# A hybrid encoder trunk on eight cores: raw own queries, column halves of the array, tokens-stationary values, stacked rotary keys, and work moved between the engines

## The chip, the cores and the metric

One Trainium2 chip, eight cores. Every core computes the output rows of its own 64 tokens and needs no other core; the time is that of the slowest core, in microseconds (us). All data is float32; where a product is written as several passes, the operands are split by hand into a high part (rounded to fp32r) and a low part (the rest).

## What is computed

The input has 512 tokens of 1024 numbers; a token stands on a grid of 8 rows by 64 columns. Two layers follow, each a mixer and a SwiGLU feed-forward with residuals, and a last RMS norm:

```
h = h + even_mixer(rmsnorm(h))      # layer 0
h = h + swiglu(rmsnorm(h))
h = h + odd_mixer(rmsnorm(h))       # layer 1
h = h + swiglu(rmsnorm(h))
y = rmsnorm(h)
swiglu(h) = (silu(h @ w_gate) * (h @ w_up)) @ w_down        # 1024 -> 2816 -> 1024
```

The even mixer has eight heads A (latent attention: queries from a normed rank of 256, keys and values from a normed rank of 128, a rotary key of 32 shared by the heads) and eight heads B (rotary on 64, three dilated windows whose softmaxes are joined, here as one softmax with the logarithm of a count added to the scores). The odd mixer has 16 heads over a window of 8 grid rows by 16 grid columns with a learned bias for each head.

## The kernel before, in words

A core owns 8 grid columns, that is NQ = 64 tokens. The odd mixer needs a window of 23 columns, W = 184 tokens, so layer 0 is computed for 184 tokens (keys and values of its mixer for all 512), and the feed-forward of layer 1 for 64 alone. The own tokens come first in every tile.

**The order of the work** is a list of 212 slots (`_slots`). A slot holds one chunk of weights (128 rows by up to 1024 columns, up to 512 KB) or nothing. Each engine's program walks the same slots and does, at fixed lags behind a chunk, what it has to do for it: `past(s)` is the chunk of the slot before, `tile_at(s, lag)` the score tile of layer 0, `pair_at(s, lag)` the pair of heads of layer 1. Engines wait for each other by semaphores alone, and each goes strictly in its own order.

Phases of the list: `ckv`, `kpe`, `cq` (the latent rank, rotary key and query rank), `vB` (B values), `vA`, `A` and `B` (the parts of four pairs of heads each), `eo` (output projection), `u0` (44 chunks: two gate, two up, for 11 pairs of hidden tiles), `d0` (22), `c` (24: key, query and value of eight pairs), `oo` (8), `u1` (44), `d1` (22).

**Weights** come through SP's DMA queue, in order, into named places (`_places`, `PLACE`): NEAR, TOP, EARLY, MIDDLE, LATE, RING1, RING2, LAST. A place is free for the next chunk when VectorE has split the old one, or TensorE has used it. Regions laid over other tiles open later: EARLY after layer 0's head outputs, LATE after the second residual norm, RING1 and RING2 after the last chunk of `c`. 

**Splits.** Most chunks are split ahead of use: ScalarE copies the high part (`split` in its program, L855), VectorE subtracts it from the raw weights (L1120), for some chunks of `c` GpSimd does. `_split_slot` says in which slot; from `u0` on there is a ring of four split chunks.

**Products.** `product` (L512 to L514) takes three fp32r passes, high by high, high by low, low by high. `pair_product` (L519, L520) does the same for 184 tokens with weights stationary in two: one pass over the high and the low tokens side by side, 368 columns, and one of 184. Plain fp32 matmuls on unsplit data take two records each. `own_product` (L661, L662) does the 64 own tokens: they are stationary, 64 columns wide, and two matmuls write the lower and the upper 64 partitions of one bank, so each takes one half of the array's columns.

**Layer 0's attention.** Per pair of heads three score tiles of 128 rows by 512 keys (`scores`, L566 and L570): the first head's 128 queries, 56 of the first with 64 of the second, 128 of the second. VectorE takes the minimum (L1136, L1140), ScalarE the exponent with its sum (L881), VectorE the reciprocal (L1145), GpSimd multiplies (`normalise`, L1462), TensorE transposes (L578), ScalarE and VectorE copy, and `outputs` (L596) multiplies with the values of both heads: 128 columns of values by 376 columns of probabilities, of which each head keeps its half. B keys and queries are turned by a copy of swapped partitions on ScalarE and a product with a table on GpSimd (L1517, L1520). The tables tBk and tBq are multiplied by the norm on GpSimd right after the first norm (L1490, L1492).

**Norms.** The squares of x are made by ScalarE and VectorE, four each, and added by GpSimd and VectorE (L1484, L1318); `first_norm` sums them over partitions (L535). `residual_norm` does so for the two later norms (L543), with additions on GpSimd (L1471). Roots are on ScalarE (L871), reciprocals on VectorE (L1129).

**The start of u0.** VectorE adds the output projection to the residual (L1211), ScalarE makes the high part of x times gain (L855), VectorE the low part (L1224), tile by tile; the first chunk waits for each.

**A quad of u0** (four chunks): ScalarE copies the low halves out of PSUM, VectorE adds them to the gates (L1233) and multiplies by the norm (L1235), ScalarE takes silu (L926), GpSimd multiplies by the norm again (L1526), VectorE adds up (L1242), GpSimd multiplies both (L1531), ScalarE and VectorE make the high and low hidden tiles (L855, L1120), which `d0` reads.

**Layer 1's attention.** Per pair: key, query and value chunks (`use`, phase `c`), all three with the weights stationary; values come out as dimensions by tokens and are transposed (L611), the probabilities too (L618), 92 keys at a time; scores L602, outputs L630.

**The end.** ScalarE and VectorE scale half the rows each, SP stores four pieces (L502).

## Time and profile before

| what | us |
|---|---|
| runs | 502.53, 510.86, 513.39; median 510.86 |
| profiled execution | 503.33 |
| its span on the slowest core (7) | 501.4 |
| spans of the other cores | 495.8 to 498.4 |
| TensorE busy | 459.6 (92% of the span) |
| VectorE, ScalarE, GpSimd busy | 277.8, 228.7, 129.1 |
| DMA | 106.60 MB, mean 213 GB/s |

The profiled execution is one run, and all rows below come from core 7 of it. A matmul's duration in the rows holds its latency, about 0.2 us more than the distance to the next one. Busy shares of TensorE therefore look fuller than they are; what counts is how many records go into a stretch. "L519" is line 519 of the kernel before.

### The profile page before, as it was taken

The page shows a single profiled execution, that of the slowest core. Times are in us where ns is not written, and L with a number is a line of the kernel's source. Part 1 is how long each engine was busy: PE and PEld are TensorE (multiplying, and loading weights), DVE is VectorE, ACT ScalarE, POOL GpSimd, SP SyncE. Part 2 cuts the span into 40 slices and gives each one's busy share as a digit, 9 for nine tenths or more (in the row PEclk, how much of TensorE's full clock was granted, in tenths as well). Part 3 has the DMA queues.
Part 4 walks back from the last instruction along what each step waited for, and adds up shares of the span by engine and source line. Part 5 has one row for each costly group of instructions (what it writes and reads, how often), then busy time and mean ns, then how long its engine had stood idle before and what let it go on. Part 6 is the DMA issues. An engine that isn't in the chain of part 4 may idle for free.

```text
span 501.4 us, 7127 instructions; the slowest of 8 cores (495.8 to 501.4 us)
## 1 busy us (share of the span) xinstructions
PE 459.6 (92%) x2638; PEld 365.5 (73%) x2638; DVE 277.8 (55%) x432; ACT 228.7 (46%) x409; POOL 129.1 (26%) x99
## 2 busy tenths in 40 slices
PE   0898999899999979999999996999989999899995
PEld 0676877677667868999989886999979996333431
DVE  2678456455444166676887686566488984211200
ACT  3522555565553165646554653554566562311201
POOL 2442103231433111333366432000423340000000
PEclk9998999999999997999999998999999999899999
DMA  8973222120143649999877667976699967999990
GB/s 201 324 213 102 69 80 73 43 63 1 42 145 109 210 162 308 328 345 324 277 211 225 198 212 222 285 242 220 192 286 332 351 243 213 311 343 352 302 324 21
DMA packets 33601, 106.60 MB, mean 213 GB/s; under 512 B 3936, under 2 KB 5728, under 8 KB 33568
## 3 DMA queue, kind: packets, MB, share of 16 engines
q1 hardware_dynamic: 32832, 104.85, 65.6%
q10 hardware_dynamic: 736, 1.31, 0.8%
q8 instruction: 21, 0.34, 0.3%
q14 instruction: 12, 0.10, 0.1%
HBM read 105.88 MB, written 0.26 MB: 212 GB/s over the span
## 4 chain that ended last, share of the span: by engine, by line
PE 59%; DVE 16%; issue 11%; ACT 5%; POOL 5%; DMA 2%; SPq 1%; DVEq 0%; ACTq 0%; POOLq 0%
PE ps L661 12%; PE ps L519 12%; PE ps L520 5%; DVE w_lo L1120 4%; PE ps L596 4%; PE ps L730 4%; PE ps L512 3%; PE ps L514 3%; PE ps L513 3%; PE ps L566 3%; DMA x_all<-in_xT 2%; POOL hid L1531 2%; PE ps L570 2%; PE ps L578 2%; PE ps L720 2%
## 5 line engine op out<-in xcount | busy, mean ns | idle before, releaser
L519 PE MATMUL ps<-xb,w_hi 128*128 128x368 f32 (+1 forms) x272 | 82.1, 371 | 6.9 <-DVE xb L1224 3.4
L519 PE MATMUL ps<-xb,wf_hi 128*128 128x368 f32 (+1 forms) x272 | 77.4, 358 | 0.5 <-DVE xb L1224 0.5
L520 PE MATMUL ps<-xb,w_lo 128*128 128x184 f32 (+1 forms) x272 | 67.5, 248 | 0.0
L520 PE MATMUL ps<-xb,wf_lo 128*128 128x184 f32 (+1 forms) x272 | 66.3, 244 | 0.0
L519 PEld LDWEIGHTS ps<-xb,w_hi 128*128 128x128 f32 x272 | 52.5, 193 | 11.8 <-DVE w_lo L1120 7.2
L520 PEld LDWEIGHTS ps<-xb,w_lo 128*128 128x128 f32 x272 | 53.4, 196 | 0.0
L520 PEld LDWEIGHTS ps<-xb,wf_lo 128*128 128x128 f32 x272 | 52.0, 191 | 0.0
L519 PEld LDWEIGHTS ps<-xb,wf_hi 128*128 128x128 f32 x272 | 51.3, 188 | 0.7 <-DVE xb L1224 0.7
L1120 DVE TENSOR_TENSOR w_lo<-w_raw,w_hi 128x512 fp32r<-128x512 f32 (+2 forms) x36 | 34.2, 957 | 20.5 <-ACT w_hi L855 20.3
L1462 POOL TENSOR_TENSOR p<-p,small 128x512 f32<-128x512 f32 x24 | 25.7, 1078 | 47.2 <-DVE small L1145 47.2
L1120 DVE TENSOR_TENSOR w_lo<-w_early,w_hi 128x1024 fp32r<-128x1024 f32 x22 | 26.8, 1222 | 18.8 <-ACT w_hi L855 18.7
L512 PE MATMUL ps<-xn_hi,w_hi 128*128 128x512 f32 (+1 forms) x48 | 22.5, 468 | 12.8 <-DVE xn_lo L1307 12.8
L1526 POOL TENSOR_TENSOR gated<-gated,rms_b 128x368 f32<-128x368 f32 x11 | 19.2, 1749 | 56.2 <-ACT gated L926 56.2
L855 ACT ACTIVATE w_hi<-w_raw 128x512 fp32r<-128x512 f32 (+2 forms) x37 | 27.1, 739 | 14.2 <-PE ps L514 6.0
L1120 DVE TENSOR_TENSOR wf_lo<-w_early,wf_hi 128x1024 fp32r<-128x1024 f32 x21 | 31.0, 1482 | 4.1 <-ACT wf_hi L855 4.1
L519 PE MATMUL ps<-h,wf_hi 128*128 128x368 f32 x80 | 24.7, 377 | 4.1 <-DVE h L1120 3.9
L519 PE MATMUL ps<-h,w_hi 128*128 128x368 f32 x96 | 27.8, 360 | 0.6 <-DVE w_lo L1120 0.3
L855 ACT ACTIVATE wf_hi<-w_early 128x1024 fp32r<-128x1024 f32 x24 | 25.0, 1048 | 6.1 <-PE ps L520 6.1
L855 ACT ACTIVATE w_hi<-w_early 128x1024 fp32r<-128x1024 f32 x24 | 24.9, 1047 | 1.0 <-PE ps L520 1.0
L1531 POOL TENSOR_TENSOR hid<-hid,gated 128x368 f32<-128x368 f32 x11 | 21.0, 1913 | 11.3 <-DVE hid L1242 11.3
L520 PE MATMUL ps<-h,w_lo 128*128 128x184 f32 x96 | 23.8, 248 | 0.0
L730 PEld LDWEIGHTS ps<-o,w_raw 128*128 128x128 f32 x128 | 20.1, 190 | 4.1 <-issue 4.1
(267 smaller groups left out, 1054.3 us busy)
## 6 DMA issues: line engine op xcount, KB each, us to landing
w_early<-in_w_u SPq DMA_DIRECT2D x36, 512.0 KB, 12.4
w_early<-in_w_d SPq DMA_DIRECT2D x23, 512.0 KB, 5.3
w_raw<-in_w_u SPq DMA_DIRECT2D x19, 512.0 KB, 5.4
w_early<-in_w_c SPq DMA_DIRECT2D x12, 512.0 KB, 6.3
w_raw<-in_w_d SPq DMA_DIRECT2D x10, 512.0 KB, 4.8
w_late<-in_w_u SPq DMA_DIRECT2D x10, 512.0 KB, 18.2
w_raw<-in_w_B SPq DMA_DIRECT2D x16, 256.0 KB, 2.7
w_raw<-in_w_eo SPq DMA_DIRECT2D x8, 512.0 KB, 5.7
```

Source lines behind the costliest of these rows:

```text
L512: mm(dst, lhs[0], rhs[0], start=first, stop=False, **kw)
L513: mm(dst, lhs[0], rhs[1], start=False, stop=False, **kw)
L519: mm(halves(dst[:, 0:2 * n], n), lhs[0], pair, start=first, stop=False, skip_group_check=True)
L520: return mm(dst[:, 0:n], lhs[1], pair[:, 0, :], start=False, stop=final, skip_group_check=True)
L596: last = mm(ps[:, OB, 0:PTW], v[:, k, pair * P:(pair + 1) * P], pt[:, g % 2, k, :], start=(k == 0), stop=(k == 3))
L661: mm(ps[0:NQ, bank, 0:n], lhs, w[:, 0:n], start=first, stop=final)
L730: last = mm(ps[:, m // 2, (m % 2) * W:(m % 2 + 1) * W], raw_tile(c, j), o[:, k, :], start=(k == 0 and m % 2 == 0), stop=(k == 7), skip_gro ...
L855: return nc.scalar.activation(out, in_, ACT.Copy, scale=scale)
L1120: return tt(out, full, high.bitcast(F32), sub)
L1462: tt(pu, pu, rden[:, t:t + 1].to_broadcast([P, n]), mul).then_inc(norm_done, 1)
L1526: tt(gated[:], gated[:], twice(rms_b[:]), mul).then_inc(srms_done, 1)
L1531: tt(hid[:], hid[:], gated[:], mul).then_inc(hid_done, 1)
```

## The change

1. **Own queries raw.** The query chunks of layer 1 aren't split any more. `own_scaled` on GpSimd makes x times gain for the 64 own tokens (`xo`); the tokens are stationary, 64 columns, the raw weights move, 128 columns; even and odd k go to the two halves of the array. ScalarE copies the result (`query_rows`), and one matmul with `pair_sum` adds the two halves and turns them (`turn_queries`), VectorE scales.
2. **Values tokens-stationary.** The eight value chunks are a phase `cv` of their own ahead of the keys and queries, by k: chunk `cv` k needs row block k of all eight raw chunks (`values_raw`), so its first split waits for all eight landings, and their places come free together. Tokens 0 to 119 take three passes of 512, the last 64 tokens' high and low parts stand side by side and take two. A matmul with a column of the identity (`norm_column`) gives the norm by token. No value transposes are left; keys are taken as 120 and 64.
3. **Column halves.** `outputs` and `outputs_c` do each head by itself, 64 columns wide, in two halves of the array; the middle score tile of A does its two heads so.
4. **Stacked rotary keys.** `kpe`'s high and low weights are 128 stationary columns; two passes of 512 per k instead of three; ScalarE and VectorE add the two halves.
5. **VectorE for GpSimd**: the normalisation of layer 0 (a tensor_scalar in `denominators`), both products of a quad (`gate_scaled`, and in `up`), all splits. The squares of x are all on ScalarE, their sum all on VectorE, one after another. The squares of the first residual are summed by TensorE in PSUM. The tables tBk and tBq are multiplied after `vB` 5.
6. **First three chunks of u0 together** (`first_chunks`), k outermost, with the norm's matmuls between; their splits stand one to two slots sooner, in a second ring whose place (`second_ring`) is free sooner; PSUM banks by `feed_bank`.
7. **Order.** the chunks A 2 and A 3 stand one B chunk later; `eo` 0 takes tiles 2 and 3 last, and the last two of `eo` 6 go to `eo` 7; key copies of A stand before the copies of transposed tiles; the late places open one slot sooner, and seven of the nine without the wait for the norm.
8. **Ends.** The gains' transfer goes to ScalarE's queue, the constants behind it; ScalarE stores half of the result.

Core of the diff:

```
+    s += [("cv", k) for k in range(KT)] + [("c", i) for i in range(16)]
+    s += [("oo", i) for i in range(6)] + [None, ("oo", 6), ("oo", 7)]
...
             def outputs(g):
                 for k in range(4):
-                    last = mm(ps[:, OB, 0:PTW], v[:, k, pair * P:(pair + 1) * P], pt[:, g % 2, k, :], start=(k == 0), stop=(k == 3))
+                    for hd, a in ((0, 0), (1, OFF1)):
+                        last = mm(ps[hd * HD:(hd + 1) * HD, OB, a:a + W], v[:, k, pair * P + hd * HD:pair * P + (hd + 1) * HD],
+                                  pt[:, g % 2, k, a:a + W], start=(k == 0), stop=(k == 3))
...
+            def turn_queries(q):
+                pe.wait_ge(q_rows_done, q + 1)
+                mm(ps[:, TURNED_Q, 0:NQ], q_rows, pair_sum[:, 0:NQ], start=True, stop=True).then_inc(q_turned, 1)
...
+            def first_chunks(c):
+                pe.wait_ge(w_lo_ready, SPLIT_NO[c + TOGETHER - 1] + 1)
+                for k in range(KT):
+                    pe.wait_ge(xb_low, k + 1)
+                    for n in range(TOGETHER):
+                        last = pair_product(ps[:, feed_bank(n), :], tile(c + n, k), xb0[:, k, :, :], k == 0, k == KT - 1)
...
+                    if k % 2 == 1:
+                        for a in range(2):
+                            last = mm(ps[:, 5, 0:W], ones, sq_b[:, k // 2, a * W:(a + 1) * W], ...)
...
                 elif phase == "kpe":
                     for k in range(KT):
-                        last = product(ps[0:2 * ROPE, 1, :], tile(c, k, 2 * ROPE), xn(k, 0, S), k == 0, k == KT - 1)
+                        mm(ps[:, 1, :], kw[:, k, :, :], xn_hi[:, k, :], start=(k == 0), stop=False)
+                        last = mm(ps[:, 1, :], kw[:, k, :, :], xn_lo[:, k, :], start=False, stop=(k == KT - 1))
...
+                elif phase == "cv":
+                    for g in range(2):
+                        product(ps[0:V1, V_BANK + g, :], (xb[:, i, 0, 0:V1], xb[:, i, 1, NQ:W]), (hi[:, w], lo[:, w]), i == 0, i == KT - 1)
+                        both = xb[:, i, :, :].rearrange("p z n -> p (z n)")[:, V1:W + NQ]
+                        mm(ps[:, V_BANK + 2 + g, :], both, hi[:, w], start=(i == 0), stop=False)
+                        last = mm(ps[:, V_BANK + 2 + g, :], both, lo[:, w], start=False, stop=(i == KT - 1))
...
+                        for k in range(KT):
+                            h0 = k % 2 * NQ
+                            last = mm(ps[h0:h0 + NQ, Q_BANK, 0:P], xo[:, k, :], raw_tile(c, k), start=(k < 2), stop=(k >= KT - 2))
...
             def denominators(t):
+                if t < NT:
+                    nc.vector.tensor_scalar_mul(p[:, t % 4, :], p[:, t % 4, :], rden[:, t:t + 1]).then_inc(norm_done, 1)
+            def gate_scaled(q):
+                tt(gated[:], gated[:], twice(rms_b[:]), mul).then_inc(srms_done, 1)
             def up(q):
+                tt(hid[:], hid[:], gated[:], mul).then_inc(hid_done, 1)
```

## Rows read from the trace of the kernel before

**Rows 1.** Busy time by stage: us, then busy us (instructions), clock, DMA share, GB/s

```profile
core 7: us, PE busy (x) PEld busy (x) DVE busy (x) ACT busy (x) POOL busy (x), PEclk, DMA share, GB/s
11.40:69.70 58.30, 53.61 (x228) 41.90 (x229) 38.96 (x46) 26.19 (x42) 16.69 (x12) 0.97 0.56 165
69.70:183.80 114.10, 111.14 (x526) 83.14 (x524) 53.28 (x121) 54.61 (x121) 32.93 (x32) 1.00 0.29 94
183.80:201.00 17.20, 13.80 (x70) 12.80 (x70) 12.25 (x18) 11.66 (x21) 3.57 (x4) 0.80 0.83 259
201.00:298.40 97.40, 93.78 (x643) 89.81 (x641) 71.18 (x77) 54.74 (x79) 43.73 (x25) 1.00 0.82 267
298.40:313.50 15.10, 11.05 (x64) 10.61 (x65) 10.06 (x11) 6.24 (x8) 3.67 (x2) 0.89 0.71 213
355.10:418.20 63.10, 59.91 (x450) 57.96 (x449) 52.33 (x101) 38.05 (x82) 21.46 (x15) 1.00 0.83 276
```

**Rows 2.** The chain of waits in order of time: start, us, engine and line

```profile
34.83 5.94 DVE w_lo L1120 x3
...
42.09 1.36 PE ps L826 x2
...
91.60 2.53 PE ps L596 x8
...
110.36 1.72 PE ps L566 x4
```

**Rows 3.** Busy time of shorter stretches: values, one pair, its query chunk, the tail

```profile
50.85:64.91 14.06, 14.06 (x61) 11.30 (x60) 5.03 (x9) 6.86 (x11) 2.02 (x2) 1.00 0.24 62
397.73:405.65 7.92, 7.70 (x58) 7.45 (x59) 7.09 (x14) 4.75 (x12) 2.93 (x2) 1.00 0.87 339
405.94:407.87 1.93, 1.93 (x19) 1.93 (x18) 1.83 (x5) 0.00 (x0) 0.00 (x0) 1.00 0.41 127
...
420.00:487.00 67.00, 65.20 (x334) 25.25 (x334) 11.12 (x24) 11.53 (x20) 0.49 (x1) 0.97 0.99 323
```

**Rows 4.** Timeline of GpSimd near 36 us: start, us, operation

```profile
36.48 2.37 POOL L1490 TENSOR_TENSOR tBk<-tBk,rms 128x1024 f32<-128x1024 f32 x1
```

**Rows 5.** Timeline within a quad of u0

```profile
240.17 1.22 DVE L1120 TENSOR_TENSOR w_lo<-w_early,w_hi 128x1024 fp32r<-128x1024 f32 x1
240.42 1.79 POOL L1526 TENSOR_TENSOR gated<-gated,rms_b 128x368 f32<-128x368 f32 x1 [4.40 <-ACT gated L926]
...
241.33 1.98 DVE L1120 TENSOR_TENSOR wf_lo<-w_raw,wf_hi 128x1024 fp32r<-128x1024 f32 x1
...
242.63 0.36 PE L519 MATMUL ps<-xb,w_hi 128*128 128x368 f32 x1
...
242.91 0.36 PE L519 MATMUL ps<-xb,w_hi 128*128 128x368 f32 x1
```

**Rows 6.** Timeline of TensorE in u1: own tokens in two column halves

```profile
445.23 0.59 PE L661 MATMUL ps<-w_early,xP 128*64 128x512 f32 x1
445.24 0.59 PE L662 MATMUL ps<-w_early,xP 128*64 128x512 f32 x1
445.66 0.59 PE L661 MATMUL ps<-w_early,xP 128*64 128x512 f32 x1
```

**Rows 7.** Timeline of TensorE in the output projection oo: one chunk, two transposes, the next chunk

```profile
420.45 0.64 PE L661 MATMUL ps<-w_late,oP 128*64 128x512 f32 x1
...
421.46 0.42 PE L611 MATMUL ps<-cst,vT 128*92 128x128 f32 x2
421.81 0.64 PE L661 MATMUL ps<-w_late,oP 128*64 128x512 f32 x1
```

**Rows 8.** The page's costliest groups: the normalisation, busy us, mean ns, idle before

```profile
L1462 POOL TENSOR_TENSOR p<-p,small 128x512 f32<-128x512 f32 x24 | 25.7, 1078 | 47.2 <-DVE small L1145 47.2
```

**Rows 9.** Timeline of TensorE in d0: the wait for the last hidden pair

```profile
308.52 0.44 PE L519 MATMUL ps<-h,wf_hi 128*128 128x368 f32 x1 [3.92 <-DVE h L1120]
```

**Rows 10.** Timeline of the end: issue of the four result transfers

```profile
497.10 2.40 SPq L502 DMA_DIRECT2D out_y<-rows  x4
```

More of the change, by code:

```diff
@@ L131, in _places @@
 def _places():
-    free = [(OPENS[region], region, n) for region in CHUNKS_IN for n in range(CHUNKS_IN[region])]
+    free = [(OPENS[region] + (2 if region == LATE and n < 2 else 0), region, n)
+            for region in CHUNKS_IN for n in range(CHUNKS_IN[region])]
     for c in range(max(EO0, U0 - CHUNKS_IN[NEAR]), U0):
@@ L136, in _places @@
     for c in range(U0, len(CHUNKS)):
-        first = min(range(len(free)), key=lambda k: free[k])
+        if CHUNKS[c][0] == "cv":
+            first = [(region, n) for _, region, n in free].index((EARLY, CHUNKS[c][1]))
+        else:
+            first = min(range(len(free)), key=lambda k: free[k])
         _, region, n = free[first]
@@ L169, in raw_before @@
     return None
-def by_pool(c):
-    return CC0 <= c < OO0 and (c - CC0) % 3 == 1
-LO_COUNT = {}
-_k = [0, 0]
-for _c in SPLIT:
-    _k[by_pool(_c)] += 1
-    LO_COUNT[_c] = _k[by_pool(_c)]
+LOADS = list(range(len(CHUNKS)))
+_cv, _kq = CHUNK["cv", 0], CHUNK["c", 0]
+LOADS[_cv:_kq + 5] = [*range(_kq, _kq + 5), *range(_cv, _kq)]
 LANDINGS = []
@@ L245, in build @@
         row_sum, row_scale = small[:, 101:102], small[:, 102:103]
+        rcol_c = small[:, 96:98]
         front = ExitStack()
@@ L498, in _ @@
                     sp.dma_start(x[:], xT[:, :, 0:W]).then_inc(res_landed, 16)
-            for a, done in ((0, fin_act), (S // 2, fin_dve)):
-                sp.wait_ge(done, 1)
-                for hd in range(2):
-                    sp.dma_start(out[:, hd * S + a:hd * S + a + S // 2], rows[hd * NQ:(hd + 1) * NQ, a:a + S // 2]
-                                 ).then_inc(stored, 16)
+            sp.wait_ge(fin_dve, 1)
+            for hd in range(2):
+                sp.dma_start(out[:, hd * S + S // 2:(hd + 1) * S], rows[hd * NQ:(hd + 1) * NQ, S // 2:S]).then_inc(stored, 16)
             sp.wait_ge(stored, 64)
@@ L563, in scores @@
                     pe.wait_ge(kpe_act, 1)
[L564 to L566 removed]
+                    if r == 1:
+                        mm(dst[0:HD], qA[0:QA, buf, P:P + HD], kA[0:QA, buf, 0, :], start=True, stop=True)
+                        last = mm(dst[HD:P], qA[0:QA, buf, 5 * HD:6 * HD], kA[0:QA, buf, 1, :], start=True, stop=True)
+                    else:
+                        hd, a = ((0, 0), None, (1, 3 * P - 8))[r]
+                        last = mm(dst, qA[0:QA, buf, a:a + P], kA[0:QA, buf, hd, :], start=True, stop=True)
                 else:
@@ L627, in outputs_c @@
                     pe.wait_ge(oP_dve, q)
-                for k in range(2):
-                    c = slice(k * P, (k + 1) * P)
-                    last = mm(ps[:, OB, 0:P], vC[0:KC, q % 2, c], ptC[0:KC, q % 2, c], start=(k == 0), stop=(k == 1))
+                else:
+                    pe.wait_ge(vC_act, 3)
+                    pe.wait_ge(vC_dve, 3)
+                g, r = divmod(q, 4)
+                for plane, rows, a in ((g, slice(0, V1), 0), (2 + g, slice(0, HD), P)):
+                    for hd in range(2):
+                        h = slice(hd * HD, (hd + 1) * HD)
+                        last = mm(ps[h, OB, h], vC[rows, plane, r * P + hd * HD:r * P + (hd + 1) * HD],
+                                  ptC[rows, q % 2, a + hd * HD:a + (hd + 1) * HD], start=(a == 0), stop=(a == P))
                 last.then_inc(pv_done, 1)
@@ L977, in own_rows @@
                 act.wait_ge(chunk_used, after_chunk("oo", 7))
-                copy(rows[0:NQ, :], ps[0:NQ, K_BANK, :]).then_inc(half_act, 1)
-            act.dma_start(cst[:, 0:2 * P + NQ], consts).then_inc(cst_landed, 16)
+                copy(rows[0:NQ, :], ps[0:NQ, OO_BANK, :]).then_inc(half_act, 1)
+            act.dma_start(gain[:], gains).then_inc(gain_landed, 16)
             split(0)
@@ L1111, in _ @@
             copy(rows[:, 0:S // 2], rows[:, 0:S // 2], row_scale).then_inc(fin_act, 1)
+            act.wait_ge(fin_act, 1)
+            for hd in range(2):
+                act.dma_start(out[:, hd * S:hd * S + S // 2], rows[hd * NQ:(hd + 1) * NQ, 0:S // 2]).then_inc(stored, 16)
         @block.vector
@@ L1513, in _ @@
                     nc.gpsimd.memset(qB[:], 0.0).then_inc(zero_done, 1)
+                    tt(tBk[:], tBk[:], twice(rms[:]), mul).then_inc(tab_done, 1)
+                    tt(tBq[:], tBq[:], twice(rms[:, 0:W]), mul).then_inc(tab_done, 1)
                 if phase == "B" and i % 4 == 1:
```

484 lines of the change are left out of this document (271 added, 213 removed).

## Prediction

> **What bounds the kernel now.** Read the table by stage first [rows 1]. From 69.7 to 183.8 us TensorE is busy 111.14 of 114.10 us, no other engine is over 83% busy in any stage (VectorE, 52.33 of 63.10 from 355.1), and the DMA share there is 0.83 at most. So TensorE bounds nearly all of it, and two things can shorten the time: fewer TensorE microseconds, and no waits of TensorE. The same table shows where it waits: 183.8 to 201 (13.80 busy of 17.20, clock 0.80), 298.4 to 313.5 (11.05 of 15.10, clock 0.89), and 201 to 298.4, where the busy share looks full but 97.40 us go for 643 matmul records. Second, the chain of waits [rows 2] for what stands between two pieces of TensorE work and for the length of whole groups. Third, the timeline where the chain names VectorE or GpSimd.
>
> The sum is made against the profiled execution, 503.33 us (span 501.4). The three runs shown are 502.53, 510.86 and 513.39, so it lies 7.5 us under their median, at the fast end.
>
> **Front (11.4 to 69.7).** The rotary keys take 8 x 2 instead of 8 x 3 matmuls of 512 columns; 60 such records took 14.06 us [rows 3], 0.234 each, so 8 fewer are -1.9. The gains' transfer leaves SP's queue ahead of x, and the 160 KB of constants go behind: -0.5 (between 0 and -1). The squares go to ScalarE alone and the seven additions to VectorE, without GpSimd; seven at some 0.7 end near 25.5, before TensorE reaches the norm, which saves its wait there: -1.1. Then the chain has VectorE alone: three weight splits 5.94 us from 34.83, and the next matmul of a sum at 42.09 [rows 2]. In that stretch GpSimd multiplied tBk (2.37 us) [rows 4]; a split of 512 columns costs about 0.6 elsewhere. That multiplication (and tBq's) now stands after the sixth value chunk. The three splits become 1.9 and the idle of about 2.7 us ahead of 42.09 goes, with the half clock that followed it (some 1.9 us): -4.6. Moved, the two still cost VectorE 3 to 4 us of blocked splits among vB 6 and A 0, where TensorE is about 3 us behind: +1 (0 to +3). The added ScalarE copy and VectorE add for the low key rows lie beside the norms, 0. Front: -7 (-3 to -9).
>
> The Trainium skill, "SBUF — State Buffer", section "SBUF: two separate sides", says that VectorE with two SBUF inputs and GpSimd take one port pair in turn, each for a whole instruction. The trace agrees: beside GpSimd a split of 1024 columns took 1.98, alone 1.22 [rows 5].
>
> **Attention and its output (69.7 to 183.8).** Outputs of a pair of heads: four matmuls of 128 columns of weights by 376 moving, 2.53 us a group [rows 2], become eight of 64 by 184 in two column halves of the array. In the own feed-forward such halves start 0.01 us apart and a pair takes 0.42 per record [rows 6]: full overlap. Then a group is 2.53 x 184/376 = 1.24: -1.29 x 8 = -10.3. If the halves don't overlap it stays 2.5. The middle score tile of an A pair, 1.72 [rows 2], becomes 0.86: -0.86 x 4 = -3.4 (or 0). I take full overlap for both, since the only halves in the trace overlap fully.
>
> Each change between whole array and halves costs: in the output projection a chunk took 1.01 (420.45 to 421.46) and the two transposes after it 0.35 [rows 7], where an undisturbed chunk takes 0.86 (two pairs of 0.43, [rows 6]) and two transposes of 92 columns, by their share of a pair, about 0.2. So some 0.25 a round trip; 12 of them: +3 (0 to +5). The Trainium skill, "TensorEngine Tiling (Array Packing)", "Key Properties", says that changing the tiling mode drains TensorE; it speaks against this change, and the rows show it small.
>
> The normalisation leaves GpSimd (24 x 1.078 [rows 8]) for VectorE at 0.3 to 0.75 each; VectorE is busy 53.28 of 114.10 [rows 1], with 24 x 0.7 it is 70 of about 100. But exponent, reciprocal, product and next minimum now form one loop of about 2.7 us a tile, and slots with 2.5 us of TensorE work exist: +3 (0 to +8). The later B splits and the earlier key copy remove the wait near 87, the new order of the first output chunk most of the one near 148: -1.9. At the end the o copies wait for no late split and two products fill their wait: -1.7. Sum -11 (+4 to -18).
>
> **First feed-forward chunks (183.8 to 201).** Three chunks are now done together, k outermost, so TensorE follows the arrival of xb instead of standing for it: 24 products x 0.28 [rows 5] = 6.7, plus 8 norm matmuls 2.5 instead of two 0.6, and the squares' additions leave GpSimd. TensorE starts at about 184.0 and ends them at 193.2, at full clock. Chunk 3 follows to 195.5. Chunk 4's split stands behind root, reciprocal (1.3) and gate on VectorE, ready 4.3 after the norm: a new stall of 2.1, to 197.6 against 201: -3.5 (0 to -5.6; if the stall lowers the clock, -1.8).
>
> **Steady feed-forward (201 to 298.4).** A product is 0.28 (242.63 to 242.91 [rows 5]); 320 of them are 89.6, 7.8 under 97.4. The excess comes from a loop through GpSimd: its two products of 1.8 and 1.9 hold up the hidden copy on ScalarE, that the next splits, and TensorE waits 0.3 to 0.7 per chunk. On VectorE both cost 0.54. Its load per four chunks: before 1.98 + 3 x 1.22 + 4 x 0.54 = 7.8, after 4 x 1.22 + 6 x 0.54 = 8.1 of 8.96 us. Laid out in program order the tightest split is ready 3.6 us ahead: -7 (0 to -7.8).
>
> **Start of the down projection (298.4 to 313.5).** 32 products are 9.0 of 15.1; TensorE waits 3.92 for the last low half of h [rows 9], then runs at half clock. The chain loses 1.9 of GpSimd and becomes 0.7 + 0.54 + 0.54 + 0.51, then two splits and 0.53, ready 5.2 after the last up chunk where TensorE asks at 5.6: -5.7 (0 to -6).
>
> **Second mixer (355.1 to 418.2).** A pair took 7.92 [rows 3], of it the query chunk 1.93, key and value 2.28 each. Values: 8 chunks x 10 records x 0.234 = 18.7, as much as before. Queries: 16 records of 128 columns in halves, 0.86 (1.7 without overlap), plus a turn of 0.2. After, per pair: 2.28 + 0.86 + 0.2 + 0.29 score + 0.22 turn + 0.25 outputs + 0.35 for changes of mode = 4.45; x 8 = 35.6, with values and norms 55.3 against 63.4. VectorE and ScalarE have some 3.2 us of work per 4.45. One us for the hand-over of the value banks: -7 (0 to -10).
>
> **Rest.** Output projection: fewer changes of mode, the value transposes gone, -1. Result transfers on two queues instead of four in a row over 2.40 us [rows 10]: -1. The late places open a slot sooner and some weights land earlier, which nothing on TensorE waits for: 0 (rival c has the other end).
>
> Sum: 7 + 11 + 3.5 + 7 + 5.7 + 7 + 1 + 1 = 43.2. 503.3 - 43.2 = 460.
>
> **Rivals.** (a) *The halves overlap only at 512 columns.* Then 10.3 + 3.4 + 8 x 0.85 = 20 us stay out and the mode changes are paid: 480. For it: narrow tiles load weights as often as wide ones. Against: every half in [rows 6] overlaps. 0.07. (b) *VectorE becomes the bound in the feed-forward.* It has 0.9 us of slack in 8.96; if waits on ScalarE use it up, the 7 don't come and part of the 3.5: 469. For it, 90% load; against, the splits stand up to 3.6 us ahead of need. 0.12. (c) *The weights come too late in the tail.* 75 chunks (the last key chunk to the end), 39.3 MB, go after the values begin. TensorE reaches that point near 321 and needs the last near 451, 130 us, so 302 GB/s. The tail moved 323, the second mixer 339 [rows 3]: 8 to 14 us in hand. The eight value places free together, so a gap of some us is possible: 466. 0.10. (d) *The other side.* The same transfers, with less per core when all eight ask sooner: from 226 GB/s down (39.3 MB in 174 us) the last chunk lands after 495 and the kernel is slower than before, at 220 about 508. The two stretches of [rows 3] with a full queue show 323 and 339. 0.02. (e) *Mode changes and the VectorE loop cost nothing:* 454 or less. 0.07. The forecast itself 0.62.
>
> **How the numbers follow.** Likeliest: 460. Its own spread, the terms' ends taken half way, is 451 to 469. For 8 in 10 I take 447 to 477: (e) at the low end, (b) and (c) at the high one, and a median at the slow side of the scatter seen before (+1.5%, 467) is in it; (a) and (d) are left out with the tails. Faster by over 2% (about what a measurement of this kernel can tell) needs under 500: all cases but (d), and some doubt: 0.95; within 2% 0.03; slower 0.02.
>
> **What would show it.** Outputs groups of 1.25 us instead of 2.53; no VectorE split over 1.3 us beside GpSimd before 45; feed-forward chunks 2.24 us apart with nothing over 0.1 at their edges; no TensorE wait for h; one new wait of about 2 us at the fifth chunk; query chunks of 0.9 us; DMA share near 1 from the values on, and no TensorE wait for a landing. Wrong would be: halves that start one after the other, TensorE waits for w_lo in a steady rhythm, or waits for transfers after the second mixer.

## The result, and where the time went

| | before | after |
|---|---|---|
| median of the runs, us | 506.69 (501.17 to 513.39, 4 runs) | 463.3 (457.19 to 469.14, 4 runs) |
| profiled execution, us | 503.33 | 457.19 |
| its span on the slowest core (7) | 501.4 | 455.4 |

The ratio of the undisturbed runs is 0.9113, with a 95% interval of 0.9058 to 0.9169: 8.9% faster. The forecast was 460.0 for the profiled execution, with 447 to 477 as its range. In some executions the cores of one die run at a lower clock than the others; below, such runs are left out and stages are read from a core that shows the full clock. Line numbers of the profile after are those of the changed kernel.

The top of the page after: span, then the busy time of three engines with its share.

```profile
span 455.4 us, 7207 instructions; the slowest of 8 cores (453.1 to 455.4 us)
...
PE 433.4 (95%) x2699; PEld 346.1 (76%) x2699; DVE 273.0 (60%) x469; ACT 226.1 (50%) x411; POOL 35.6 (8%) x42
```

GpSimd's work has nearly gone (129.1 to 35.6 us), but VectorE, which took it over, is no busier than before (277.8 to 273.0). The same operations are shorter there, its splits no longer run beside GpSimd, and it also lost work: the query chunks aren't split any more, and values aren't turned. Busy time by stage, with the columns of [rows 1]; the first six lines answer to the six there, the last two are the output projection and the second feed-forward:

```profile
11.40:61.90 50.50, 48.96 (x213) 40.01 (x214) 37.66 (x46) 28.20 (x47) 10.03 (x8) 1.00 0.63 187
61.90:166.00 104.10, 101.01 (x590) 77.41 (x588) 63.38 (x148) 56.87 (x125) 7.40 (x8) 1.00 0.33 96
166.00:177.90 11.90, 11.65 (x82) 11.54 (x81) 5.60 (x12) 8.33 (x18) 0.00 (x0) 1.00 0.99 288
177.90:269.05 91.15, 90.51 (x642) 89.67 (x641) 82.76 (x106) 60.66 (x83) 7.34 (x5) 1.00 0.97 314
269.05:278.00 8.95, 8.95 (x66) 8.95 (x65) 6.52 (x8) 5.12 (x6) 0.00 (x0) 1.00 0.76 218
319.50:374.20 54.70, 53.99 (x416) 46.75 (x415) 33.89 (x77) 28.82 (x70) 4.41 (x8) 1.00 0.97 310
374.20:386.70 12.50, 11.63 (x78) 5.02 (x77) 3.71 (x15) 4.00 (x18) 0.99 (x2) 1.00 0.96 269
386.70:450.50 63.80, 62.09 (x325) 23.95 (x325) 9.48 (x18) 9.51 (x14) 0.00 (x0) 1.00 0.91 301
```

Laid against [rows 1], stage by stage (the limits of the last three of before are read from the starts of the same matmuls):

| stage | before | after | change | predicted |
|---|---|---|---|---|
| start to first A score | 69.7 | 61.9 | -7.8 | -7 |
| attention and output projection | 114.1 | 104.1 | -10.0 | -11 |
| first chunks of u0 | 17.2 | 11.9 | -5.3 | -3.5 |
| rest of u0 | 97.4 | 91.15 | -6.25 | -7 |
| first chunks of d0 | 15.1 | 8.95 | -6.15 | -5.7 |
| rest of d0 | 41.6 | 41.5 | -0.1 | 0 |
| second mixer | 63.1 | 54.7 | -8.4 | -7 |
| oo | 12.0 | 12.5 | +0.5 | -1 |
| u1 and d1 | 65.5 | 63.8 | -1.7 | 0 |
| end | 5.7 | 4.9 | -0.8 | -1 |
| sum | | | -46 | -43.2 |

Every granted clock in the windows after is 1.00, where 0.97, 0.80 and 0.89 stood in three of the six windows before: in these stages a part of the gain is the clock that fell behind a wait. One slow stretch the window hides: the first matmuls of 128x512 stand 0.43 us apart (to 18.7 us, before the change to 15.4) and later ones 0.23; why is not shown. The records per stage show which gains are work and which are waits. The rest of u0 has 642 records against 643 and 6.25 us less: waits alone. The second mixer has 416 against 450, TensorE's busy time fell by 5.9 us and its idle time from 3.2 to 0.7: mostly work.

The column halves in layer 0, in a timeline of TensorE:

```profile
128.27 1.47 PE L634 MATMUL ps<-pt,vB 128*64 128x184 f32 x16
129.67 0.33 PE L615 MATMUL ps<-cst,p 128*128 128x128 f32 x1
```

From start to start a group of head outputs takes 1.40 where [rows 2] have 2.53; the middle score tile, 1.72 there, is 1.00. In the front the three splits that cost 5.94 beside GpSimd [rows 2, 4] cost half of it with little of GpSimd beside them:

```profile
31.20 2.93 DVE L1234 TENSOR_TENSOR w_lo<-w_raw,w_hi 128x512 fp32r<-128x512 f32 x3
...
31.42 1.55 POOL L1617 TENSOR_TENSOR tK<-tK,rms 64x512 f32<-64x512 f32 x1 [14.74 <-DVE rms L1243]
```

Even here they aren't alone: GpSimd still multiplies the rotary key (tK) beside the middle one. And at the end the results leave on two queues side by side, 1.2 us each, not one after another over 2.40 [rows 10]:

```profile
452.03 1.16 SPq L538 DMA_DIRECT2D out_y<-rows  x2
452.19 1.17 ACTq L1225 DMA_DIRECT2D out_y<-rows  x2
```

What is left stands in the chain of waits. Near the first chunk of the output projection:

```profile
133.78 2.49 PE ps L807 x16
136.28 1.79 issue
138.07 1.47 PE ps L634 x16
```

"Issue" is time for which the profile names no releaser; it doesn't mean that there was none. `outputs` (L634) of the sixth pair waits for ScalarE's copy of its last transposed tile, and ScalarE's timeline has that copy last:

```profile
134.50 0.72 ACT L980 ACTIVATE p<-p,small 128x512 f32<-128x512 f32 x1
...
136.67 0.72 ACT L980 ACTIVATE p<-p,small 128x512 f32<-128x512 f32 x1 [1.02 <-DVE small L1254]
137.30 0.19 ACT L980 ACTIVATION_READ_ACCUMULATOR p<-p,small 128x1 f32 x1
137.39 0.58 ACT L953 ACTIVATE pt<-ps 128x512 f32<-128x512 f32 x1
```

The copy could have run in the 1.02 us in which ScalarE waited for a minimum. It ends at 137.97, and TensorE goes on at 138.07.

### The profile page after: what moved, and what is told of

Read it like the earlier page. It is cut to its first block, busy times and chain, and to the rows that moved or that the text cites. A ratio compares the mean times of both kernels' runs of the same rounds, so it can differ in the third digit from the quotient of the medians.

```text
span 455.4 us, 7207 instructions; the slowest of 8 cores (453.1 to 455.4 us)
## 1 busy us (share of the span) xinstructions
PE 433.4 (95%) x2699; PEld 346.1 (76%) x2699; DVE 273.0 (60%) x469; ACT 226.1 (50%) x411; POOL 35.6 (8%) x42
## 4 chain that ended last, share of the span: by engine, by line
PE 84%; ACT 4%; DVE 4%; issue 4%; DMA 2%; SPq 0%; ACTq 0%; DVEq 0%
PE ps L554 21%; PE ps L714 13%; PE ps L555 9%; PE ps L547 5%; PE ps L548 5%; PE ps L549 5%; PE ps L807 4%; PE ps L634 2%; PE ps L615 2%; PE ps L607 2%; PE ps L795 2%; DMA x_all<-in_xT 2%; ACT w_hi L953 1%; PE ps L603 1%; PE ps L715 1%
## 5 line engine op out<-in xcount | busy, mean ns | idle before, releaser
L554 PE MATMUL ps<-xb,w_hi 128*128 128x368 f32 x208 | 60.9, 361 | 0.7 <-DVE w_lo L1234 0.3
L554 PE MATMUL ps<-xb,wf_hi 128*128 128x368 f32 x208 | 60.4, 360 | 0.2 <-DVE hid L1365 0.2
L555 PE MATMUL ps<-xb,w_lo 128*128 128x184 f32 x208 | 51.5, 248 | 0.0
L555 PE MATMUL ps<-xb,wf_lo 128*128 128x184 f32 x208 | 51.3, 247 | 0.0
L554 PEld LDWEIGHTS ps<-xb,w_hi 128*128 128x128 f32 x208 | 39.1, 188 | 1.7 <-DVE w_lo L1234 1.1
L555 PEld LDWEIGHTS ps<-xb,wf_lo 128*128 128x128 f32 x208 | 39.8, 191 | 0.0
L555 PEld LDWEIGHTS ps<-xb,w_lo 128*128 128x128 f32 x208 | 39.8, 191 | 0.0
L554 PEld LDWEIGHTS ps<-xb,wf_hi 128*128 128x128 f32 x208 | 39.1, 188 | 0.7 <-issue 0.7
L807 PE MATMUL ps<-o,w_raw 128*128 128x184 f32 x128 | 21.6, 320 | 0.4 <-DVE o L1444 0.4
L547 PEld LDWEIGHTS ps<-xn_hi,w_hi 128*128 128x128 f32 x41 | 8.6, 210 | 16.2 <-DVE w_lo L1234 5.9
## 6 DMA issues: line engine op xcount, KB each, us to landing
w_early<-in_w_u SPq DMA_DIRECT2D x37, 512.0 KB, 16.3
```

The lines of the kernel that those rows point to most:

```text
L547: mm(dst, lhs[0], rhs[0], start=first, stop=False, **kw)
L554: mm(halves(dst[:, 0:2 * n], n), lhs[0], pair, start=first, stop=False, skip_group_check=True)
L555: return mm(dst[:, 0:n], lhs[1], pair[:, 0, :], start=False, stop=final, skip_group_check=True)
L807: last = mm(ps[:, m // 2, (m % 2) * W:(m % 2 + 1) * W], raw_tile(EO0 + n // 8, n % 8), o[:, k, :], start=(k == 0 and m % 2 == 0), stop=(k ...
```

## Experiments

All start from the changed kernel. A core's start differs by up to 2.3 us from core to core of one run (first A score 59.6 to 61.9 us), but from there most stages repeat within 0.1 us on all cores at full clock and in all kernels that don't touch them: attention and output projection 104.5 (from the first A score to the first product of u0), second mixer 55.3 (from the first value product to the first product of oo), second feed-forward 62.4. The exception is u0, 102.6 to 103.2 from core to core; that spread lies in its chunks 4 to 9 (14.9 to 15.6), and from chunk 10 on it is 76.16 everywhere. Stage times below are measured so, between starts of matmuls. Half a microsecond means something in the first three, and in u0 only between like cores. By starts, attention was 115.5 before; the 1.0 us of wait for the first tile of xb lies in this count.

**1. Halves in turn.** Do the two halves overlap because they are narrow, or because neighbours alternate?

```
-                for k in range(4):
-                    for hd, a in ((0, 0), (1, OFF1)):
+                for hd, a in ((0, 0), (1, OFF1)):
+                    for k in range(4):
...
-                        for k in range(KT):
+                        for k in (0, 2, 4, 6, 1, 3, 5, 7):
```

> Same matmuls as in the changed kernel, but those of one column half stand together: in the head outputs four of the first head and then four of the second, in the own queries the four even k and then the four odd ones. Theory A (two halves run side by side only where neighbours in the queue use different halves): an outputs group goes from 1.40 us back to 2.2 to 2.5 (8 groups, +6.4 to +8.8), a query chunk from 0.92 to about 1.7 (8 chunks, +6.2); the whole +10 to +15 us on the profiled 457.2, 467 to 472, ratio to the kernel before about 0.935. Theory B (the gain comes from the narrower shape, whatever the order): groups stay at 1.40 and 0.92, time within 1 us of 457.2.

Measured: 464.7 us, ratio 0.9252 (0.9232 to 0.9271). An outputs group took 2.04 to 2.07, a query chunk 1.51 (with the head outputs behind it 1.89 for 1.40), attention 109.8 (+5.3), mixer 57.7 (+2.3). The order matters, but neither theory fits: half of the overlap is still there. The timeline of TensorE for a query chunk (L856), in which the eight records of the odd half stand last in the queue, shows why:

```profile
361.90 1.25 PE L856 MATMUL ps<-w_early,o 128*64 128x128 f32 x13
362.89 0.27 PE L682 MATMUL ps<-ptC,vC 120*64 120x64 f32 x1
362.99 0.27 PE L856 MATMUL ps<-w_early,o 128*64 128x128 f32 x1
363.00 0.22 PE L682 MATMUL ps<-ptC,vC 120*64 120x64 f32 x1
363.10 0.38 PE L856 MATMUL ps<-w_early,o 128*64 128x128 f32 x2
363.32 0.54 PE L682 MATMUL ps<-ptC,vC 120*64 120x64 f32 x6
```

Head outputs of the other half (L682) start while three query records that stand ahead of them are still to come. So TensorE takes an instruction for a free half a few records early. In the outputs groups it is the same: the ninth record, the first of the second half, started 6 ns after the fifth, with three of the first half to come. Eight of sixteen records ran beside others there, and all sixteen do when neighbours alternate. The mixer lost 2.3 us where eight chunks grew by 0.5 each, since the wait that stands behind them (experiment 8) filled up first.

**2. Head outputs whole.**

```
-                    for hd, a in ((0, 0), (1, OFF1)):
-                        last = mm(ps[hd * HD:(hd + 1) * HD, OB, a:a + W], v[:, k, pair * P + hd * HD:pair * P + (hd + 1) * HD],
-                                  pt[:, g % 2, k, a:a + W], start=(k == 0), stop=(k == 3))
+                    last = mm(ps[:, OB, 0:PTW], v[:, k, pair * P:(pair + 1) * P], pt[:, g % 2, k, :], start=(k == 0), stop=(k == 3))
```

> Only the head outputs of layer 0 go back to four matmuls of 128 columns by 376. Theory A (the term of the prediction is TensorE time): a group takes 2.53 instead of 1.40, +1.1 x 8 = +9, less 0.05 to 0.2 per change of mode that goes (-0.4 to -1.6): stage from the first A score to the end of the output projection 111.5 to 112.7 instead of 104.1, whole 464.5 to 466. Theory B (part of it is only exchanged against waits: the two of 2.1 and 1.0 us near 137 and 91 vanish under the longer groups): +5 to +6, 462 to 463.

Measured: 487.7 us for the profiled execution, in which cores 2 to 5 show the full clock. On these the spans are 462.1 to 463.9 and attention and output projection 112.8, +8.3. Theory A. What a change of mode costs is read from the neighbours of a group. First TensorE around one group of head outputs here (core 3), then behind the same group in the changed kernel, where it starts at 128.27:

```profile
131.11 1.41 PE L793 MATMUL ps<-xq,w_raw 128*128 128x184 f32 x8
132.36 2.69 PE L633 MATMUL ps<-pt,vB 128*128 128x376 f32 x8
134.89 0.60 PE L615 MATMUL ps<-cst,p 128*128 128x128 f32 x4
135.32 1.02 PE L607 MATMUL ps<-kB,qB 128*128 128x512 f32 x2
```

```profile
129.67 0.66 PE L615 MATMUL ps<-cst,p 128*128 128x128 f32 x4
130.16 1.02 PE L607 MATMUL ps<-kB,qB 128*128 128x512 f32 x2
```

The group is 2.53 long here and 1.40 there. Eight pairs of records at 0.156 are 1.25; the other 0.15 of the 1.40 is a first gap of 0.20 and a last one of 0.25 between pairs that otherwise stand 0.15 to 0.16 apart. Outside the group another 0.15 goes: the four transposes behind it take 0.49 instead of 0.43, and the chunk part ahead of it (L793 here, L795 there) 1.34 instead of 1.25. A round trip so costs 0.30, where I had 0.25. For two groups, which stand behind a wait, the part ahead of them costs nothing. The Trainium skill, "TensorEngine Tiling (Array Packing)", "Key Properties", says that a change of mode drains TensorE; these gaps agree.

**3. The two products of a quad on GpSimd again.**

```
VectorE:
-                tt(gated[:], gated[:], twice(rms_b[:]), mul).then_inc(srms_done, 1)
...
-                tt(hid[:], hid[:], gated[:], mul).then_inc(hid_done, 1)
GpSimd:
+                    tt(gated[:], gated[:], twice(rms_b[:]), mul).then_inc(srms_done, 1)
...
+                    tt(hid[:], hid[:], gated[:], mul).then_inc(hid_done, 1)
```

> Only the two products of a quad of the first feed-forward (gate times norm again, hidden) go back to GpSimd. Theory A (the loop through GpSimd was what held the steady part and the start of the down projection): steady part from 91.2 back to 95 to 97.5, first four chunks of the down projection from 9.0 to 13 to 15 with a lower clock; +8 to +12, 465 to 469. Theory B (the splits that stand earlier and VectorE taking every split already removed the stall; the products have slack on either engine): 0 to +2 in the steady part, the wait at the down projection grows by 2 x 1.3 = 2.6 less the 0.4 in hand: +2 to +4 in all, 459 to 461.

Measured: 472.5 us, spans 468.2 to 470.6. Busy time of one quad in the steady part and of the start of d0:

```profile
214.60:224.33 9.73, 9.48 (x66) 9.03 (x66) 7.31 (x8) 5.57 (x9) 3.69 (x2) 1.00 1.01 301
275.00:290.50 15.50, 11.32 (x66) 10.65 (x66) 10.99 (x12) 7.15 (x9) 3.67 (x2) 0.89 0.67 231
```

A quad takes 9.7 to 10.0 us instead of 8.96 with the same 64 products, u0 lost 9.1, and the start of d0 on core 7 is what it was before the change, to the hundredth: 15.14, with a wait of 3.9 for h and the clock at 0.89, as in [rows 1, 9]. Theory A, and more: 15.3 us, over the 12.4 that both stages had gained. From chunk 10 on u0 takes 83.8, as before the change; the excess lies in chunks 4 to 9, which take 16.3 to 16.7 here, 13.4 to 13.8 before and 14.9 to 15.6 in the changed kernel. Taken out alone, this one move is worth a third of the whole change, its largest single part. How much of it is the hand-overs to GpSimd, and how much the slower splits beside it, no run here separates.

**4. Normalisation on GpSimd again.**

```
VectorE:
-                    nc.vector.tensor_scalar_mul(p[:, t % 4, :], p[:, t % 4, :], rden[:, t:t + 1]).then_inc(norm_done, 1)
GpSimd:
+                    normalise(t, p[:, t % 4, :], S)
```

> Only the normalisation of the 24 tiles of layer 0 goes back to GpSimd (1.08 us each there, 0.49 to 0.60 on VectorE now). Theory A (the chain minimum, exponent, reciprocal, normalisation of a tile is in places the bound, 2.7 us a tile against 2.5 us slots): it grows by 0.5 to 0.6 a tile where slots are short, some 12 of 24 tiles: attention and output projection 104.1 to 107 to 111, whole +3 to +7. Theory B (VectorE's own queue was the bound; taking 24 x 0.5 from it gives as much as the longer chain costs): within 1 us, or up to 2 less.

Measured: 458.2 us, attention and output projection 106.3, +1.8. Between the two. In this stretch VectorE was busy for 58.3 us against 63.4, so of the 12 us of products taken off it 7 came back, as longer work beside GpSimd. TensorE waited 1.8 us for GpSimd's product in two places. The move is worth 1.8 us, at two tiles where the slot is short, not at twelve.

**5. Tables early.**

```
             pool.wait_ge(tB_landed, 16)
+            tt(tBk[:], tBk[:], twice(rms[:]), mul).then_inc(tab_done, 1)
+            tt(tBq[:], tBq[:], twice(rms[:, 0:W]), mul).then_inc(tab_done, 1)
...
                 if past(s) == ("vB", 5):
...
-                    tt(tBk[:], tBk[:], twice(rms[:]), mul).then_inc(tab_done, 1)
-                    tt(tBq[:], tBq[:], twice(rms[:, 0:W]), mul).then_inc(tab_done, 1)
```

> Only the two table products on GpSimd go back to right behind the first norm, ahead of the splits of the B values. Theory A (GpSimd's SBUF instructions held three VectorE splits there, and TensorE behind them, as the prediction says): a wait of 2 to 3 us of TensorE near 37 us and slower splits of 1.2 to 2 us; the first A score 3 to 4.6 us later (61.9 to 65 to 66.5). Theory B (the squares' additions that left GpSimd had moved the splits out of the way already): first A score within 1 us.

Measured: 461.6 us. Timeline of VectorE and GpSimd on core 7:

```profile
30.41 6.03 DVE L1234 TENSOR_TENSOR w_lo<-w_raw,w_hi 128x512 fp32r<-128x512 f32 x3
...
32.14 2.37 POOL L1619 TENSOR_TENSOR tBk<-tBk,rms 128x1024 f32<-128x1024 f32 x1
34.48 1.41 POOL L1621 TENSOR_TENSOR tBq<-tBq,rms 128x368 f32<-128x368 f32 x1
```

Theory A: three splits 6.03 instead of 2.93, and a gap of 2.73 before the next matmul of a sum. From the first norm's matmul to the first A score it is 35.8 us in the changed kernel on core 7, here 38.4 on core 7, 40.0 on six cores and 41.2 on core 6. The kernel before shows the same three values: 38.5 on one core, 40.0 to 40.1 on six and 41.2 on one. The Trainium skill, "SBUF — State Buffer", "SBUF: two separate sides", has VectorE with two SBUF inputs and GpSimd hold the port in turn; this agrees. The difference between the cores is the clock, in windows of the same kernel, core 7 and then core 5:

```profile
34.30:46.00 11.70, 9.22 (x44) 7.35 (x43) 10.42 (x12) 3.62 (x7) 1.59 (x2) 1.00 0.37 100
```

```profile
34.30:46.00 11.70, 9.22 (x38) 6.96 (x37) 10.42 (x12) 3.73 (x7) 1.79 (x2) 0.85 0.40 109
```

The same gap of 2.73 us (2.48 of it idle) left core 7 at full clock and cost six others 1.6 us more; core 6, at 0.71, lost 2.8 more. The prediction's 4.6 was the sum of both: 2.6 of it falls on every core, and with the clock it is 4.2 on most.

**6. First chunks in turn.**

```
-                for k in range(KT):
-                    for n in range(TOGETHER):
+                for n in range(TOGETHER):
+                    for k in range(KT):
```

> The first three chunks of u0 one after another, the norm's matmuls behind them. Theory A (doing them together is what lets TensorE work while the scaled residual arrives): the first chunk stands until the last tile, and the first four chunks take 3 to 4 us more than 10.4. Theory B (the last tile's low part is there 3.4 us after the first product, so only the first chunk is stretched, from 2.24 to about 3.9, and the two others cover nothing): +0 to +1 us, and what shortened this stage was that the arrival itself became quicker.

Measured: 458.1 us. The first four chunks took 13.05 instead of 11.51, chunk 4 behind them 0.45 less, so u0 lost 1.3 on core 7 and 1.0 by the median of the cores. Nearer to B: the last low tile of xb is ready 3.4 us after the first product (5.1 before the change, when three of the eight subtractions ran beside GpSimd), so there is little to cover. The edit also lets each of the three chunks wait for its own split.

Of the 5.3 us of this stage some 4 come from elsewhere. Read from the records, by starts: before, TensorE stood in four waits, 3.0 us, and then lost some 2.8 to a half clock (an estimate: ten products and four norm matmuls from 189.97 on took 6.35 where they take about 3.5 at full clock). The changed kernel has neither, and pays 1.9 for 12 more norm matmuls.

**7. Late places held back.**

```
-                    if PLACE[c][1] < 2:
-                        sp.wait_ge(ss_done, SUM_AT["od"])
+                    sp.wait_ge(ss_done, SUM_AT["odcol"])
```

> All nine late places wait for the value norm's column matmuls (near 331 us) instead of the end of the down projection (319.5), so SP's queue stands some 11 us longer with most of the tail's weights behind it. Theory A (the weights of the tail have 8 to 14 us in hand, as worked out in rival c): second mixer and tail grow by 0 to 3 us, TensorE waits for landings only if at all in the last key chunks. Theory B (the transfers are what the second half stands on; the kernel is within a few us of them): +8 to +11 us, with waits of TensorE or ScalarE for landings.

Measured: 463.0 us; second mixer 55.3 as in the changed kernel, second feed-forward 65.4 to 68.1 instead of 62.4. Waits of TensorE on core 3 in the tail: total, times, longest.

```profile
PE ps L713 <- DMA w_raw<-in_w_d: 2.1, 4, 1.1
...
PE ps L713 <- DMA w_early<-in_w_d: 0.6, 3, 0.2
```

The nine late transfers were issued some 11 us later, but the queue caught up with part of it: the last weights landed 5.9 to 8.1 us later, and 3.0 to 5.7 of that came out as time, at the very end, in d1. So the tail has 2.4 to 3.3 us in hand, not the 8 to 14 of rival (c). The changed kernel shows the same: on core 7 its last chunk lands at 446.2 and is first used at 448.6, where the first chunk of d1 had landed 16 us ahead of its use. From the values on 39.3 MB took 126.7 us there, 310 GB/s, and rival (c) reckoned with 323 to 339. In experiments 1 to 3 the tail began 7 to 16 us later and took the same 62.39: nothing there waits for weights as the kernel stands.

**8. Three changes of order.** The wait of 1.79 us above; ScalarE's issue of four transfers near 180 and 184 us; and a cycle in the second mixer. Rows of the changed kernel there, TensorE first, then VectorE and ScalarE:

```profile
364.25 0.36 PE L646 MATMUL ps<-cst,o 128*128 128x64 f32 x2
364.88 0.55 PE L652 MATMUL ps<-kC,o 128*128 128x184 f32 x2 [0.27 <-DVE small L1400]
```

```profile
364.38 0.34 DVE L1400 CUSTOM_DVE_ANT_0 bt<-ps,bt 128x184 f32<-128x184 f32 x1
...
364.76 0.45 ACT L1041 ACTIVATE bt<-bt,small 128x184 f32<-128x184 f32 x1 [2.65 <-DVE small L1400]
...
365.88 1.05 ACT L953 ACTIVATE w_hi<-w_late 128x1024 fp32r<-128x1024 f32 x1
366.83 0.27 ACT L953 ACTIVATE o<-ps 128x128 f32<-128x128 f32 x1
366.97 1.23 DVE L1234 TENSOR_TENSOR w_lo<-w_late,w_hi 128x1024 fp32r<-128x1024 f32 x1 [1.21 <-ACT w_hi L953]
```

The score (L652) waits for the minimum of the pair before. That stands on VectorE behind split, queries and keys; the split waits for ScalarE's high part; and that stands behind the exponent, which waits for the minimum. Over two pairs VectorE is busy for 72% of the time and ScalarE for 40%, but each waits for the other in turn, and the cycle sets 4.99 us a pair in the last pairs.

```
ScalarE, ahead of the exponent:
+                early = tile_at(s, 3) == 17
+                if early:
+                    turned(17)
VectorE, minimum ahead of the splits:
+                q = pair_at(s, 4)
+                if q is not None:
+                    minima_c(q)
                 for c in SPLIT_AT.get(s, ()):
                     split(c)
ScalarE's transfers (bias, mask, constants, last gains) to SP:
-                    act.dma_start(bt[:], bias).then_inc(bias_landed, 16)
...
+                if c == U0 + 22:
+                    sp.wait_ge(chunk_used, U0)
...
+                    sp.dma_start(bt[:], bias).then_inc(bias_landed, 16)
```

> Three changes of order, no work changed. (1) ScalarE copies the last transposed tile of the sixth pair of heads ahead of the next exponent: the wait of 2.1 us before the outputs at 138 goes down to 0 to 1 us. (2) In the second mixer VectorE takes the minimum ahead of the next split: the cycle minimum, exponent, high split, low split, queries, keys of 4.99 us a pair is cut, pairs at 4.5 to 4.6, mixer 55.3 to 53.5 to 54.5. (3) The transfers that ScalarE issues near 180 and 184 us go to SP's queue: the steady part loses 0.5 to 1 us. Theory A (these waits are on the path): 3 to 4 us in all, 453 to 454 against 457.2. Theory B (each wait removed comes back at the next one): under 1.5 us.

Measured: median 453.3 (452.68 to 453.94, 4 runs), ratio 0.9025 (0.9006 to 0.9045): faster than both kernels, 3.9 us under the profiled run of the changed one. The two did not run side by side, so the stage times carry the comparison: attention 102.7 (-1.8), u0 101.65 on all eight cores where it was 102.6 to 103.2 (-1.0 to -1.6, so the spread between cores went too), mixer 54.1 (-1.2). The chain of waits, and then ScalarE's timeline, on core 6:

```profile
133.75 2.49 PE ps L817 x16
136.25 1.42 PE ps L644 x16
```

```profile
135.53 0.58 ACT L963 ACTIVATE pt<-ps 128x512 f32<-128x512 f32 x1
136.64 0.72 ACT L990 ACTIVATE p<-p,small 128x512 f32<-128x512 f32 x1 [0.54 <-DVE small L1258]
```

The copy ends at 136.1, the "issue" is gone, and the exponent behind it starts no later than before. A pair in the mixer takes 4.54. Theory A for all three; they were made at once, but each in a stage of its own.

**9 and 10. VectorE's reserve.** One and two products of 128x368 that nothing reads are added on VectorE to every quad of u0; the second of the two below is in experiment 10 alone.

```
                 tt(gated[:], gated[:], twice(rms_b[:]), mul).then_inc(srms_done, 1)
+                tt(halves(oP[:].rearrange("p k n -> p (k n)")[:, 0:2 * W], W), twice(rms_b[:]), twice(rms_b[:]), mul)
...
                 tt(hid[:], hid[:], gated[:], mul).then_inc(hid_done, 1)
+                tt(halves(oP[:].rearrange("p k n -> p (k n)")[:, 0:2 * W], W), twice(rms_b[:]), twice(rms_b[:]), mul)
```

> One product of 128x368 that nothing reads, added on VectorE behind the scaled gate of every quad of u0 (0.54 us each). VectorE's load of a quad goes from 8.1 to 8.64 of the 8.96 us that TensorE needs. Theory A (load decides, rival b's reserve of 0.9 us is real): steady part unchanged within 0.2 us. Theory B (the chain gate, silu, scaled gate, split decides before the load does): waits appear in every quad, +0.3 to +0.5 a quad, +3 to +5 us in all.

> A second such product behind the hidden product of every quad: 9.18 of 8.96 us. Theory A (load decides): a quad takes 9.2 to 9.3 instead of 8.96, +2 to +3 us over the nine quads, and the start of the down projection may lose 0.5. Theory B (the chain decides): +6 to +10 us.

Measured: 463.7 and 463.8 us, with cores 4 to 7 at a clock of 0.98. On cores 0 to 3, at full clock, u0 took 102.7 to 103.0 with one and 103.0 to 103.3 with two, against 102.6 to 103.2 without; from chunk 10 on it is 76.16 with one, as without, and 76.33 with two. The start of d0 is 0.7 longer in both, as the last hidden pair comes later. Even two are all but free in the steady part, which neither theory allows. The mistake is in my sum, and the timeline of VectorE in experiment 10, core 1, shows it:

```profile
206.74 1.22 DVE L1234 TENSOR_TENSOR w_lo<-w_early,w_hi 128x1024 fp32r<-128x1024 f32 x1
207.88 0.54 DVE L1358 TENSOR_TENSOR gated<-gated,rms_b 128x368 f32<-128x368 f32 x1
208.33 0.54 DVE L1359 TENSOR_TENSOR oP<-rms_b 128x368 f32<-128x368 f32 x1
208.78 1.22 DVE L1234 TENSOR_TENSOR wf_lo<-w_early,wf_hi 128x1024 fp32r<-128x1024 f32 x1
```

The next instruction starts 1.14 after a split of 1.22 and 0.45 after a product of 0.54. By starts, a quad is 4 x 1.14 and 6 x 0.45 to 0.57, some 7.5 us of 8.96 and not 8.1: a reserve of 1.4, of which two products take 0.9.

## The prediction against the runs

- **Front, right (-7.8 for -7), with one term of two kinds.** From the first norm's matmul on core 7 gained 4.3 us, and 3.5 ahead of it, as forecast. The table products give 2.6 us everywhere, and more on cores whose clock falls (experiment 5). The +1 for moving them did not show. One sign of the forecast missed: the middle of the three splits still takes 1.78, over the 1.3 allowed. Core 7, the slowest of before, came to its first A score 1 to 3 us behind the others (69.7 against 66.4 to 68.6). With its half clock in u1 (below) this makes some 3 of the 46 us its own: the median core went from 497.6 to 455.1, -42.5.
- **Column halves, right in effect and in price.** The outputs were to give 10.3 and lose 8 x 0.25 to changes of mode, 8.3 in all; experiment 2 shows 8.3. The middle score tile went from 1.72 to 1.00, with some 0.2 outside it, so about 2 for four tiles (an estimate) where the forecast has 2.4.
- **Normalisation, wrong in sign.** I charged +3 for it, as one long loop on VectorE and ScalarE. Experiment 4 shows a gain of 1.8 against leaving it on GpSimd. No such loss is in the stage: its idle time is 3.0 before and 3.1 after, and the waits that are left are 0.7 and the 1.8 below.
- **The wait in the output projection, wrong.** "The new order of the first output chunk [removes] most of the one near 148". It came back at 136, as 1.79 us, since ScalarE's copy stands behind an exponent that waits for VectorE (experiment 8).
- **First chunks of u0, wrong in one step of two.** The three together took 9.16 us, predicted 9.2. The stall of 2.1 at chunk 4 didn't come: its split stands ahead of root and reciprocal, at 175.82. Chunk 5's stands behind them and came 0.45 late, and the six chunks from 4 to 9 took 14.9 to 15.6 instead of 13.4, part of it ScalarE's issue of transfers (experiment 8: 13.98). The k-outermost order, to which I gave the gain, is worth 1.0 to 1.3 (experiment 6); most of it is waits and half clock that are gone.
- **Steady u0 and start of d0, right:** -6.25 for -7, -6.15 for -5.7, and experiment 3 shows that putting the two products back on GpSimd undoes both. Rival (b) was given too much: its 90% load was made of durations that overlap (experiments 9, 10).
- **Second mixer, right in kind, its number partly by luck:** predicted 55.3, measured 54.7. The eight pairs took 35.5 where the sum has 35.6. But the later ones took 4.99 each and not 4.45, since the cycle over two engines was not foreseen, and the total came out because the last scores and head outputs fall into oo. Query chunks took 0.92 to 1.02, turns 0.19 and more. Raw queries and tokens-stationary values were not tried alone.
- **oo, wrong sign, +0.5 for -1.** Head outputs take 0.48 where they took 0.64, a chunk with outputs behind it 0.91 where it took 1.01, and the last one still stands 1.5 us for the last heads. The value transpose of this stage (0.35) is gone, but a turn of queries and one more score (0.19 and 0.46) now fall into it: what I took as a gain here was booked in the mixer already. Mixer and oo together are -7.9 for -8.
- **u1, not foreseen, -1.7.** The same two waits (1.5 and 1.1 us, around the transposes of the result rows) stand in both kernels. Before, the clock of core 7 was at half for some 3 us behind them, and on the seven other cores this stage took 62.4 as it does now. The waits were the same, so the change didn't remove them; why the clock stayed up after is open.
- **Rivals (c) and (d) didn't come;** (c)'s reserve is 2.4 to 3.3 us, a good deal less than the prediction gave it (experiment 7). Rival (a) would have been 20 us; experiment 2 puts its largest part, the outputs, at 8.3.
- **The total of 460 for 457.2 is closer than its parts.** Errors of 1.5 to 5 us, the loop that didn't come on one side, and the wait at 136, the slower chunks 4 to 9 and oo on the other, stand against each other, and some 3 us belong to core 7 alone.

## What to carry to other kernels

When GpSimd shares a loop with VectorE and ScalarE, ask what the loop costs and not how busy each is: two products of 1.8 us a quad on an engine with over half of its time free cost 15 us. Each stood between two hand-overs and slowed VectorE beside it; which of the two weighs more was not tried. Matmuls on half the columns should alternate halves record by record, and a group of them pays some 0.3 us for the way there and back. And where a chain says "issue" or a wait ends on an engine that is half idle, lay the two engines' timelines side by side: what is first in program order may be what can wait, and three changes of order gave 4 us without touching any work.

## What the runs showed of the hardware that I had not expected

- TensorE starts an instruction for the free half of its columns some three records ahead of its turn (experiment 1). The Trainium skill, "TensorEngine Tiling (Array Packing)", "Key Properties", has tiles load weights and multiply independently of each other; the rows agree, and add that the order in the queue bounds it: 2.07 us for a group with the halves apart, 1.40 with them alternating.
- The same wait does not always cost the clock: a gap of 2.73 us left core 7 at 1.00, six cores at 0.85 and core 6 at 0.71 over the same 11.7 us (experiment 5), and before the change the same wait near 430 us lowered only core 7's.
- VectorE instructions follow each other some 0.08 us before the recorded end of the one ahead (1.14 for 1.22, 0.45 for 0.54), so a load summed from durations is 8% too high.
